# Heads 0 and 1 scored as the other six, from forget sums that are turned earlier and in column quarters

## The chip, the cores and the metric

The kernel runs on the eight cores of one Trainium2 chip, each with its own share of the work and no exchange between them. The time is that of the slowest core, in device microseconds (us). A core's engines are named as in the profile: PE (matrix unit; PEld are its weight loads), DVE (vector), ACT (scalar), POOL (GpSimd), and SP, which only issues transfers. Each runs its own list of instructions in order, and they meet at semaphores.

## What is computed

One step of a hybrid layer: x becomes x + W_out(concat[forgetting attention, short convolution]), for a prompt of 1024 frames and for 64 new frames of a running stream with 1024 cached ones. The part that the change touches is the attention:

```python
def fox_attention(q, k, v, c_q, c_k, q_pos, k_pos):
    s = jnp.einsum('bqhd,bkhd->bhqk', q, k, preferred_element_type=jnp.float32) * ATTN_SCALE
    decay = jnp.transpose(c_q, (0, 2, 1))[..., :, None] - jnp.transpose(c_k, (0, 2, 1))[..., None, :]
    s = jnp.where(k_pos[None, :] <= q_pos[:, None], s + decay, NEG)
    p = jax.nn.softmax(s, axis=-1)
    return jnp.einsum('bqhk,bkhd->bqhd', p.astype(v.dtype), v)
```

c is the running sum of log sigmoid of a projected value, one row for each of the 8 heads of 64 channels. c_q is the same for a whole row of a softmax and drops out, so what a score needs beside q.k is -c_k, here called the forget sums.

## The kernel before

Each core computes the keys, values and forget values of all 1024 prompt frames (or the new ones) in eight tiles of 128 frames (`chunk_whole`), and, for its own 128 frames and 10 new ones, 24 blocks of the other projections (`own(0)` to `own(23)`). Then come the scores and softmax of the sample (the new frames), and of heads 0 to 7 of the prompt, with the output projection between them.

Products of float32 precision are made of a high and a low part. A score of head i is q_hi.k_hi + q_hi.k_lo + q_lo.k_hi. The tile `kt[:, i, :]` has the high keys of head i on one half of the 128 partitions and the low ones on the other, and `qp_hi` has q_hi on both, so that one matmul of 128 rows gives two of the three products. The third takes `qp_lo`, with q_lo on the half of the high keys.

For heads 2 to 7 the tile `kd(i)` has a copy of the high keys on one half and the forget sums of all heads on 16 rows of the other, which are zero elsewhere. There `qp_lo` holds ones at the head's rows. So q_lo.k_hi and the forget sums come out of one matmul (L1344). `kd(i)` is filled by transfers from on-chip memory to on-chip memory: `load_kd(p)` (L447 to L453) issues four for the pair of heads 2p and 2p+1, after POOL has cleared the half (L800). Heads 0 and 1 have no such tile: their scores take three matmuls for each of two column halves of 512, the third with a selector `sel` and the sums `neg_ct` (L1341, L1342). Both forms end in one matmul that adds the causal mask (L1346).

The forget sums come out of a chain of small DVE instructions (L1023 to L1035, the last sets `neg_c_made`). They lie with frames on partitions, as 17 tiles of 128 frames by 16 (8 heads, a high and a low part), and must be turned to 16 rows of frames. PE does that (`turn_c`, L1287) in five groups of up to four tiles, each group into one bank: three groups after `own(23)`, two more after the scores against the cached keys (L1302), since banks 0 and 1 are used twice. DVE and ACT copy each group to `neg_ct` (L1051, L703).

Orders are written by hand. PE has, at the place of the change: own(19), own(20), the last `turn_k`, own(21), own(22), own(23), 9 turns, the cached scores, 8 turns, `score_sample` (L1315 to L1320), score(0), score(1), `turn_sample` (L1364, which needs the exponentials of the sample), the first half of `weigh_sample` (L1376), turn_p(0) (L1358), score(2), the second half of `weigh_sample`, turn_p(1), score(3) and so on. DVE takes a maximum for each of the nine score sets (L1055 for the sample, L1061), ACT the exponentials (L707, L716). All transfers are issued by SP into one queue, in the order of its list.

## Time and profile before

| | before |
|---|---|
| median of 3 runs | 211.66 us (210.87 to 212.23) |
| the profiled execution | 210.67 us; its slowest core (core 3) spans 208.7 us, the cores 206.3 to 208.7 us |
| busy: PE / DVE / ACT / POOL | 96% / 55% / 43% / 9% of the span |
| the chain that ended last | PE 89%, DVE 3%, DMA 3% |
| granted clock of PE | 0.992 to 1.000 of full speed |

A timeline row has the start of a group of instructions, how long the group lasts, the engine, the line, what it writes and reads, the count, and in square brackets how long the engine had stood still before it and what ended that. One `pe.matmul` of float32 data shows as two MATMULs in the trace, a transpose as one. All rows are of core 3.

### The profile page before, as it was taken

The numbers are of one execution on the slowest core, as the hardware profiler recorded it, in microseconds if no ns is written. First come the engines' busy times: TensorE is split into PE (matmuls) and PEld (weight loads), VectorE is DVE, ScalarE is ACT, GpSimd is POOL, SyncE is SP. The second block draws the span as 40 slices with busy tenths as digits, with TensorE's granted clock in tenths as the row PEclk, the third lists the DMA queues.
The fourth block names the chain that finished last, engine by engine and source line by source line (L and its number), as shares of the span: only waits on it lengthen the run. The fifth ranks groups of instructions, "written<-read, shape, count | busy, mean of one in ns | idle before, by whom it ended". The sixth has DMA issues, their size and how long they took to land.

```text
span 208.7 us, 3863 instructions; the slowest of 8 cores (206.3 to 208.7 us)
## 1 busy us (share of the span) xinstructions
PE 200.5 (96%) x1539; PEld 191.1 (92%) x1539; DVE 115.0 (55%) x276; ACT 89.3 (43%) x168; POOL 19.0 (9%) x34
## 2 busy tenths in 40 slices
PE   8689999999999999999999999999999799999994
PEld 8589999999999999999999999999976668889993
DVE  0278549616527224695623840156856779885442
ACT  2375727465513334430437242671238363633400
POOL 3000600000000000000000002003007030001033
PEclk9969999999999999999999999999999999999999
DMA  5999896999994545055462230993998888120003
GB/s 83 273 338 309 274 310 138 315 274 332 306 357 166 203 113 190 1 203 143 159 200 104 101 105 0 245 357 108 292 305 266 182 261 193 24 80 0 3 0 110
DMA packets 13394, 38.72 MB, mean 186 GB/s; under 512 B 1888, under 2 KB 4064, under 8 KB 13248
## 3 DMA queue, kind: packets, MB, share of 16 engines
q1 hardware_dynamic: 13376, 38.47, 59.7%
q8 instruction: 12, 0.20, 0.4%
q14 instruction: 6, 0.05, 0.1%
HBM read 35.14 MB, written 1.37 MB: 175 GB/s over the span
## 4 chain that ended last, share of the span: by engine, by line
PE 89%; DVE 3%; DMA 3%; issue 1%; ACT 1%; SPq 0%; POOLq 0%; ACTq 0%
PE ps L1199 22%; PE ps L1158 15%; PE ps L1160 15%; PE ps L1159 15%; PE ps L1411 7%; PE ps L1396 4%; DMA xr<-in_x_tiles 3%; PE ps L1358 3%; PE ps L1189 2%; PE ps L1339 1%; DVE neg_max L1061 1%; PE ps L1287 1%; PE ps L1344 1%; PE ps L1302 1%; DVE prob L1068 1%
## 5 line engine op out<-in xcount | busy, mean ns | idle before, releaser
L1158 PE MATMUL ps<-w_hi,xh 128*128 128x320 f32 (+1 forms) x192 | 64.0, 333 | 2.6 <-DVE xh L828 2.0
L1160 PE MATMUL ps<-w_hi,xh 128*128 128x320 f32 (+1 forms) x192 | 62.0, 323 | 0.0
L1159 PE MATMUL ps<-w_lo,xh 128*128 128x320 f32 (+1 forms) x192 | 62.0, 323 | 0.0
L1158 PEld LDWEIGHTS ps<-w_hi,xh 128*128 128x128 f32 x192 | 36.7, 191 | 3.0 <-DVE w_lo L833 3.0
L1159 PEld LDWEIGHTS ps<-w_lo,xh 128*128 128x128 f32 x192 | 36.7, 191 | 0.0
L1160 PEld LDWEIGHTS ps<-w_hi,xh 128*128 128x128 f32 x192 | 36.6, 191 | 0.0
L1199 PE MATMUL ps<-ho,ring 128*128 128x138 f32 (+1 forms) x240 | 30.4, 281 | 0.0
L1199 PEld LDWEIGHTS ps<-ho,ring 128*128 128x128 f32 x240 | 29.7, 189 | 0.0
L1199 PE MATMUL ps<-ho,w_raw 128*128 128x138 f32 (+1 forms) x144 | 18.5, 281 | 0.0
L1199 PEld LDWEIGHTS ps<-ho,w_raw 128*128 128x128 f32 x144 | 18.0, 189 | 0.0
L833 DVE SCALAR_TENSOR_TENSOR w_lo<-w_raw,small_f,w_hi 128x1032 fp32r<-128x1032 f32 (+2 forms) x9 | 11.0, 1235 | 12.3 <-ACT w_hi L556 12.3
L874 DVE TENSOR_TENSOR kt<-ps,kt 64x512 fp32r<-64x512 f32 x16 | 11.0, 688 | 7.4 <-ACT kt L613 7.1
L716 ACT ACTIVATE prob<-ps,neg_max 128x1024 f32<-128x1024 f32 x8 | 8.9, 1118 | 14.2 <-DVE neg_max L1061 14.2
L613 ACT CAST kt<-ps 64x512 fp32r<-64x512 f32 x16 | 9.3, 579 | 10.2 <-PE ps L1189 10.1
L556 ACT ACTIVATE w_hi<-w_raw,small_f 128x1032 fp32r<-128x1032 f32 (+2 forms) x9 | 9.6, 1064 | 9.2 <-DMA w_raw<-in_w_kvf 9.0
L602 ACT ACTIVATE v_sb<-ps,x_inv 128x384 f32<-128x384 f32 x8 | 4.6, 577 | 19.9 <-PE ps L1160 19.9
L823 DVE TENSOR_TENSOR xh<-xr,xh 128x1024 fp32r<-128x1024 f32 (+1 forms) x8 | 9.3, 1158 | 4.2 <-ACT xh L548 4.1
L791 POOL TENSOR_TENSOR z_sq<-z_sq 128x138 f32<-128x138 f32 x3 | 1.3, 446 | 102.8 <-ACT z_sq L682 102.5
L1061 DVE TENSOR_REDUCE neg_max<-ps 128x1 f32<-128x1024 f32 x8 | 9.8, 1219 | 0.4 <-PE ps L1346 0.4
L563 ACT ACTIVATE xt<-xt 128x1024 f32<-128x1024 f32 x8 | 8.4, 1047 | 2.7 <-DMA xt<-in_x_rows 2.7
L548 ACT CAST xh<-xr 128x1024 fp32r<-128x1024 f32 (+1 forms) x8 | 8.0, 994 | 2.9 <-DMA xr<-in_x_tiles 2.9
L1358 PE MATMUL ps<-squares_f,prob 128*128 128x128 f32 x64 | 8.5, 275 | 0.4 <-DVE prob L1068 0.4
(188 smaller groups left out, 268.3 us busy)
## 6 DMA issues: line engine op xcount, KB each, us to landing
ring<-in_w_blocks SPq DMA_DIRECT2D x20, 512.0 KB, 5.5
w_raw<-in_w_blocks SPq DMA_DIRECT2D x12, 512.0 KB, 5.5
w_raw<-in_w_kvf SPq DMA_DIRECT2D x8, 516.0 KB, 10.1
xt<-in_x_rows SPq DMA_DIRECT2D x8, 512.0 KB, 4.6
xr<-in_x_tiles SPq DMA_DIRECT2D x6, 512.0 KB, 5.8
ckt<-in_cached_kt SPq DMA_DIRECT2D x2, 1024.0 KB, 10.0
cv<-in_cached_v SPq DMA_DIRECT2D x1, 2048.0 KB, 11.7
kd_a<-kt SPq DMA_DIRECT2D x4, 256.0 KB, 3.4
```

The source lines that it names most:

```text
L556: act.activation(w_hi[:, k, c0:c1], w_raws[k % RAWS][:, c0:c1], ACT.Copy, scale=gx[:, k:k + 1]).then_inc(w_high_made if c1 == KVF else w_f ...
L613: ins = act.copy(kt[r, odd:NH:2, t * P:(t + 1) * P], bank[r])
L823: dve.tensor_tensor(v[:, ks, 1, :], x_raw(p)[:, ks, :], v[:, ks, 0, :].bitcast(F32), ALU.subtract).then_inc(x_low_made, 1)
L833: dve.scalar_tensor_tensor(out=w_lo[:, k, c0:c1], in0=w_raws[k % RAWS][:, c0:c1], scalar=gx[:, k:k + 1], in1=w_hi[:, k, c0:c1].bitcast(F32 ...
L874: ins = dve.tensor_tensor(kt[other, odd:NH:2, cols], bank[r], kt[r, odd:NH:2, cols].bitcast(F32), ALU.subtract)
L1061: dve.tensor_reduce(neg_max[:, i:i + 1], ps[:, s:s + 2, :].rearrange("p b n -> p (b n)"), AX, ALU.max, negate=True).then_inc(max_made, 1)
L1158: pe.matmul(out, a_hi, b_hi_, start=first, stop=False)
L1159: pe.matmul(out, a_hi, b_lo_, start=False, stop=False)
L1160: return pe.matmul(out, a_lo, b_hi_, start=False, stop=last)
L1199: m = pe.matmul(out, w[:, k, :], ho[:, k, cols], start=k == 0, stop=k == KD - 1)
L1358: m = pe.transpose(ps[:, 5 + g, n * P:(n + 1) * P], prob[:, i % 2, b * P:(b + 1) * P], ident)
L1411: m = pe.matmul(ps[:, bank, 0:YC], w[:, n % 2, k, :], src[:, k, :], start=k == 0, stop=k == CJ - 1)
```

## The change

Heads 0 and 1 get a tile of the other heads' kind, `kd_c`, in the second half of `pt`. `load_kd` is split: the keys wait for nothing in it, the sums wait for POOL's clearing. SP issues the transfers for heads 0 and 1 behind block 26's load and ahead of the stores of keys and values; the keys once the last tile's keys are split (`kt_low_made`), the sums once DVE has copied groups 0 and 1. The selector `sel` and the two matmuls that used it are gone. The 17 tiles of forget sums are turned in one go after own(21), two own blocks sooner: the last tile by a transpose into bank 1, the other 16 by plain matmuls with the identity, four groups side by side in the four column quarters of bank 0, so that group g comes out on partitions 32g to 32g+15. The copies to `neg_ct` follow their new places.

Left out of the diff below: the removal of `sel` and its semaphore, one more `kd_loaded` semaphore, and the two calls of `take_c` for groups 1 and 4 after own(23) on DVE.

```diff
@@ -207,7 +206,9 @@
         sums_end = spot[0]
         pt_s = put("pt_s", [P, PB + 1, P], F32)
         prob = put("prob", [P, 2, SEQ], F32)
+        pt_at = spot[0]
         pt = put("pt", [P, 2, PB, 2, P], F32)
+        kd_c = region(pt_at + PB * 2 * P * 4, spot[0])[0]("kd_c", [P, 2, SEQ], F32R)
 
         assert spot[0] <= x_at + KD * 2 * P * 4
         o_s = put("o_s", [P, P], F32)
@@ -393,14 +393,20 @@
 
         def kd(i):
 
-            return kd_a[:, i - 2, :] if i < 6 else kd_b[:, i - 6, :]
-
-        C_GROUPS = [(8, 12, 0, False), (12, 16, 1, True), (16, 17, 2, False), (0, 4, 0, True), (4, 8, 1, True)]
+            return kd_c[:, i, :] if i < 2 else kd_a[:, i - 2, :] if i < 6 else kd_b[:, i - 6, :]
+
+        C_GROUPS = [(0, 4, True), (4, 8, True), (8, 12, False), (12, 16, True), (16, 17, False)]
         S_BANK = 5
 
         def c_taken(g):
-            dve = C_GROUPS[g][3]
-            return (c_taken_dve if dve else c_taken_act), sum(C_GROUPS[n][3] == dve for n in range(g + 1))
+            dve = C_GROUPS[g][2]
+            order = [0, 1, 3] if dve else [4, 2]
+            return (c_taken_dve if dve else c_taken_act), order.index(g) + 1
+
+        def c_turned_at(g):
+            s0, s1, _ = C_GROUPS[g]
+            rows = slice(QUAD * g, QUAD * g + 2 * NH) if g < CJ else slice(0, 2 * NH)
+            return ps[rows, 0 if g < CJ else 1, 0:(s1 - s0) * P]
 
         program = ctx.enter_context(nc.Block())
 
@@ -446,11 +452,22 @@
 
             def load_kd(p):
 
-                for odd, (r, other) in enumerate(HALVES):
+                load_kd_keys(p)
+                load_kd_sums(p)
+
+            def load_kd_keys(p):
+
+                for odd, (r, _) in enumerate(HALVES):
                     i = 2 * p + odd
-                    sp.wait_ge(kd_cleared, i - 1)
-                    sp.dma_start(kd(i)[r, :].bitcast(F32), kt[r, i, :].bitcast(F32)).then_inc(kd_loaded[p - 1], 16)
-                    sp.dma_start(kd(i)[other.start:other.start + 2 * NH, :].bitcast(F32), neg_ct[0:2 * NH, 0:SEQ].bitcast(F32)).then_inc(kd_loaded[p - 1], 16)
+                    sp.dma_start(kd(i)[r, :].bitcast(F32), kt[r, i, :].bitcast(F32)).then_inc(kd_loaded[p], 16)
+
+            def load_kd_sums(p):
+
+                for odd, (_, other) in enumerate(HALVES):
+                    i = 2 * p + odd
+                    sp.wait_ge(kd_cleared, i + 1)
+                    sp.dma_start(kd(i)[other.start:other.start + 2 * NH, :].bitcast(F32), neg_ct[0:2 * NH, 0:SEQ].bitcast(F32)).then_inc(
+                        kd_loaded[p], 16)
 
             sp.dma_start(small_f[:, :], small).then_inc(small_loaded, 16)
             load_w(0)
@@ -504,6 +521,11 @@
             sp.wait_ge(chunk_made, 3 * NT)
             sp.dma_start(cv[:, :, :], cached_v).then_inc(cache_v_loaded, 16)
             load_block(NOWN + 2)
+            sp.wait_ge(kt_low_made, PB)
+            load_kd_keys(0)
+            sp.wait_ge(*c_taken(0))
+            sp.wait_ge(*c_taken(1))
+            load_kd_sums(0)
             sp.wait_ge(k_gained, 2)
             sp.dma_start(k_own, k_out[:, :]).then_inc(k_stored, 16)
             sp.wait_ge(vf_taken, NT)
@@ -517,8 +539,8 @@
             sp.dma_start(lf_new, lf[0:NS, NEW, :]).then_inc(lf_stored, 16)
             sp.wait_ge(cache_scored, 2)
             sp.wait_ge(kt_low_made, PB)
-            sp.wait_ge(*c_taken(3))
-            sp.wait_ge(*c_taken(4))
+            sp.wait_ge(*c_taken(0))
+            sp.wait_ge(*c_taken(1))
             load_kd(1)
             load_kd(2)
             for b in range(NOWN + 4, NOWN + NOUT - 1):
@@ -696,11 +718,10 @@
             kt_high(LAST)
 
             def take_c(g):
-                s0, s1, bank, dve = C_GROUPS[g]
-                if not dve:
-                    act.wait_ge(c_turned, g + 1)
-                    act.wait_ge(c_cleared, 1)
-                    act.copy(neg_ct[0:2 * NH, s0 * P:s1 * P], ps[0:2 * NH, bank, 0:(s1 - s0) * P]).then_inc(c_taken_act, 1)
+                s0, s1, _ = C_GROUPS[g]
+                act.wait_ge(c_turned, 1 if g == CJ else 2)
+                act.wait_ge(c_cleared, 1)
+                act.copy(neg_ct[0:2 * NH, s0 * P:s1 * P], c_turned_at(g)).then_inc(c_taken_act, 1)
 
             def soft_sample():
                 act.wait_ge(max_made, 1)
@@ -729,7 +750,7 @@
                 act.wait_ge(att_put, j + 1)
                 act.activation(a_sq[:, j, :], att_t[:, j, :], ACT.Square).then_inc(a_squared, 1)
 
-            for g in (0, 2):
+            for g in (4, 2):
                 take_c(g)
             act.wait_ge(block_taken, NOWN)
             act.activation(ga[:, :, :], ga[:, :, :], ACT.Silu).then_inc(gates_made, 1)
@@ -794,11 +815,12 @@
 
             pool.wait_ge(chunk_made, 3 * NT)
             pool.memset(neg_ct[:, :].bitcast(F32), 0.0).then_inc(c_cleared, 1)
-            for i in range(2, NH):
-                pool.wait_ge(*((cache_scored, 2) if i < 6 else (cache_weighed, 2)))
-                pool.wait_ge(*((kd_cleared, i - 2) if i > 2 else (c_cleared, 1)))
+            for i in range(NH):
+                if i >= 2:
+                    pool.wait_ge(*((cache_scored, 2) if i < 6 else (cache_weighed, 2)))
+                pool.wait_ge(*((kd_cleared, i) if i else (c_cleared, 1)))
                 pool.memset(kd(i)[HALVES[i % 2][1], :].bitcast(F32), 0.0).then_inc(kd_cleared, 1)
-            pool.wait_ge(kd_cleared, NH - 2)
+            pool.wait_ge(kd_cleared, NH)
             fold(a_sq, a_folded, a_squared)
             for n in range(NOUT - 1):
 
@@ -978,8 +1000,8 @@
                         for odd, (r, _) in enumerate(HALVES):
                             dve.tensor_tensor(qp_lo[r, odd:NH:2, :], q_f[r, :, 0:P], qp_hi[r, odd:NH:2, :].bitcast(F32), ALU.subtract)
                         for odd, (_, other) in enumerate(HALVES):
-                            first_of = sel_s[0:HD, QUAD + odd * QS:P:QUAD].bitcast(F32)
-                            ins = dve.tensor_copy(qp_lo[other, 2 + odd:NH:2, :], first_of.unsqueeze(2).to_broadcast([HD, CJ - 1, P]))
+                            first_of = sel_s[0:HD, odd * QS:P:QUAD].bitcast(F32)
+                            ins = dve.tensor_copy(qp_lo[other, odd:NH:2, :], first_of.unsqueeze(2).to_broadcast([HD, CJ, P]))
                         ins.then_inc(q_ready, 1)
                     take_block(b)
                     kt_low(p - 1)
@@ -1034,21 +1056,18 @@
             link(dve.tensor_copy(neg_c2[:, :, :, 0].bitcast(F32R), neg_c[:, :, :]))
             dve.tensor_tensor(neg_c2[:, :, :, 1], neg_c[:, :, :], neg_c2[:, :, :, 0], ALU.subtract).then_inc(neg_c_made, 1)
 
+            def take_c(g):
+                s0, s1, _ = C_GROUPS[g]
+                dve.wait_ge(c_turned, 2)
+                dve.wait_ge(c_cleared, 1)
+                dve.tensor_copy(neg_ct[0:2 * NH, s0 * P:s1 * P], c_turned_at(g)).then_inc(c_taken_dve, 1)
+
             take_block(21)
             kt_low(LAST)
-            for half in range(2):
-                first_of = sel_s[:, half * QS:half * QS + 1].bitcast(F32)
-                ins = dve.tensor_copy(sel[:, half, :], first_of.to_broadcast([P, P]))
-            ins.then_inc(sel_made, 1)
+            take_c(0)
+            take_c(1)
             take_block(22)
             take_block(23)
-
-            def take_c(g):
-                s0, s1, bank, by_dve = C_GROUPS[g]
-                if by_dve:
-                    dve.wait_ge(c_turned, g + 1)
-                    dve.wait_ge(c_cleared, 1)
-                    dve.tensor_copy(neg_ct[0:2 * NH, s0 * P:s1 * P], ps[0:2 * NH, bank, 0:(s1 - s0) * P]).then_inc(c_taken_dve, 1)
 
             def top_sample():
                 dve.wait_ge(scored, 1)
@@ -1278,22 +1295,22 @@
             own(20)
             turn_k(LAST)
             own(21)
-            own(22)
-            own(23)
-
-            def turn_c(g):
-                s0, s1, bank, _ = C_GROUPS[g]
-                for s in range(s0, s1):
-                    m = pe.transpose(ps[0:2 * NH, bank, (s - s0) * P:(s - s0 + 1) * P],
-                                     neg_c2[:, s, :, :].rearrange("p h n -> p (h n)"), ident)
+
+            def turn_c():
+                turned = lambda s: neg_c2[:, s, :, :].rearrange("p h n -> p (h n)")
+                pe.transpose(ps[0:2 * NH, 1, 0:P], turned(NB - 1), ident).then_inc(c_turned, 1)
+                for n in range(CJ):
+                    for g in range(CJ):
+                        m = pe.matmul(ps[QUAD * g:QUAD * g + 2 * NH, 0, n * P:(n + 1) * P], turned(CJ * g + n), ident, start=True, stop=True)
                 m.then_inc(c_turned, 1)
 
             pe.wait_ge(neg_c_made, 1)
             pe.wait_ge(q_ready, 1)
             pe.wait_ge(vf_taken, NT)
             pe.wait_ge(k_taken, 2 * NT)
-            for g in range(3):
-                turn_c(g)
+            turn_c()
+            own(22)
+            own(23)
 
             pe.wait_ge(kt_low_made, PB)
             for half in (1, 0):
@@ -1302,13 +1319,9 @@
                     m = pe.matmul(ps[j * QUAD:(j + 1) * QUAD, S_BANK + half, :], qs[:, j, :], ckt[:, j, half * 512:(half + 1) * 512],
                                   start=True, stop=True)
                 m.then_inc(cache_scored, 1)
-            for g in (3, 4):
-                pe.wait_ge(*c_taken(g - 3))
-                turn_c(g)
-
             def score_sample():
 
-                for g in (0, 1, 2):
+                for g in (4, 2, 3):
                     pe.wait_ge(*c_taken(g))
                 for half in range(2):
                     c0 = (NEW + 1) * P + half * 512
@@ -1321,27 +1334,21 @@
 
             def score(i):
                 if i == 0:
-                    pe.wait_ge(sel_made, 1)
                     pe.wait_ge(q_ready, 2)
                     pe.wait_ge(kt_low_made, PB)
                     pe.wait_ge(*c_taken(3))
-                    pe.wait_ge(*c_taken(4))
                 elif i == 1:
                     pe.wait_ge(block_taken, NOWN)
                 else:
 
                     pe.wait_ge(exp_made, i)
-                    pe.wait_ge(kd_loaded[i // 2 - 1], 64)
+                pe.wait_ge(kd_loaded[i // 2], 64)
                 for half in range(2):
                     out = ps[:, score_bank(i) + half, :]
                     cols = slice(half * 512, (half + 1) * 512)
 
                     pe.matmul(out, qp_hi[:, i, :], kt[:, i, cols], start=True, stop=False)
-                    if i < 2:
-                        pe.matmul(out, qp_lo[:, i, :], kt[:, i, cols], start=False, stop=False)
-                        pe.matmul(out, sel[:, i, :], neg_ct[:, cols], start=False, stop=half == 0)
-                    else:
-                        pe.matmul(out, qp_lo[:, i, :], kd(i)[:, cols], start=False, stop=half == 0)
+                    pe.matmul(out, qp_lo[:, i, :], kd(i)[:, cols], start=False, stop=half == 0)
 
                 m = pe.matmul(out[:, 512 - P:512], ident_b[:, :], future_b[:, :], start=False, stop=True)
                 m.then_inc(scored, 1)
```

On PE, the place from the last three own blocks to the first matmuls of score(0), before:

```order
L1199 MATMUL ps<-ho,ring 128x138 x24
L1287 MATMUL ps<-squares_f,neg_c_117 16x128 x9
L1302 MATMUL ps<-ckt,qs 32x512 x8
L1287 MATMUL ps<-squares_f,neg_c_117 16x128 x8
L1315 MATMUL ps<-neg_ct,sel_s 128x512 x2
L1318 MATMUL ps<-kt_new,qs 32x64 x4
L1319 MATMUL ps<-neg_ct,sel_s 128x64
L1320 MATMUL ps<-mask_s_b,ident_b 128x64
L1339 MATMUL ps<-kt,qp_hi 128x512
L1341 MATMUL ps<-kt,qp_lo 128x512
L1342 MATMUL ps<-neg_ct,sel 128x512
```

and now:

```order
L1216 MATMUL ps<-ho,ring 128x138 x8
L1301 MATMUL ps<-squares_f,neg_c_116 16x128
L1304 MATMUL ps<-squares_f,neg_c_116 16x128 x16
L1216 MATMUL ps<-ho,ring 128x138 x16
L1319 MATMUL ps<-ckt,qs 32x512 x8
L1328 MATMUL ps<-neg_ct,sel_s 128x512 x2
L1331 MATMUL ps<-kt_new,qs 32x64 x4
L1332 MATMUL ps<-neg_ct,sel_s 128x64
L1333 MATMUL ps<-mask_s_b,ident_b 128x64
L1350 MATMUL ps<-kt,qp_hi 128x512
L1351 MATMUL ps<-kd_c,qp_lo 128x512
```

All turns stand between own(21) and own(22), and a half of score(0) has two matmuls where it had three.

On SP, the transfers from the cached values (`cv`) to the first for heads 2 and 3, before:

```order
L505 DMA cv<-in_cached_v 128x4096
L445 DMA w_raw<-in_w_blocks 128x1024
L508 DMA out_k_own<-k_sq 128x512
L510 DMA out_v_own<-v_sb 128x512
L445 DMA w_raw<-in_w_blocks 128x1024
L512 DMA y_out<-in_x_own 128x8x138
L514 DMA out_last_u<-u_last 128x16
L516 DMA out_lf_own<-lf 128x8
L517 DMA out_lf_new<-lf 64x8
L452 DMA kd_a<-kt 64x1024
L453 DMA kd_a<-neg_ct 16x1024
```

and now:

```order
L522 DMA cv<-in_cached_v 128x4096
L451 DMA w_raw<-in_w_blocks 128x1024
L462 DMA kd_c<-kt 64x1024 x2
L469 DMA kd_c<-neg_ct 16x1024 x2
L530 DMA out_k_own<-k_sq 128x512
L532 DMA out_v_own<-v_sb 128x512
L451 DMA w_raw<-in_w_blocks 128x1024
L534 DMA y_out<-in_x_own 128x8x138
L536 DMA out_last_u<-u_last 128x16
L538 DMA out_lf_own<-lf 128x8
L539 DMA out_lf_new<-lf 64x8
L462 DMA kd_a<-kt 64x1024 x2
```

Four transfers, and the waits of SP ahead of them, stand between block 26's load and the stores; for a later pair of heads the two transfers of keys now go ahead of the two of sums.

## Rows read from the trace of the kernel before

**Rows 1.** From the page: its first line, and the chain that ended last by engine.

```profile
span 208.7 us, 3863 instructions; the slowest of 8 cores (206.3 to 208.7 us)
...
PE 89%; DVE 3%; DMA 3%; issue 1%; ACT 1%; SPq 0%; POOLq 0%; ACTq 0%
```

**Rows 2.** Stretches of 2 us: busy us of PE, PEld, DVE, ACT, POOL; clock, DMA share, GB/s.

```profile
170.00:172.00 2.00, 1.49 (x12) 0.91 (x12) 1.29 (x4) 1.79 (x4) 0.63 (x1) 1.00 1.02 383
172.00:174.00 2.00, 2.00 (x24) 1.79 (x21) 1.95 (x6) 0.80 (x1) 0.00 (x0) 1.00 1.09 311
```

**Rows 3.** Timeline of PE, own(21) to score_sample.

```profile
148.39 5.81 PE L1199 MATMUL ps<-ho,ring 128*128 128x138 f32 x48
154.03 1.15 PE L1287 MATMUL ps<-squares_f,neg_c 128*16 128x128 f32 x9
155.11 1.92 PE L1302 MATMUL ps<-ckt,qs 128*32 128x512 f32 x16
156.96 1.04 PE L1287 MATMUL ps<-squares_f,neg_c 128*16 128x128 f32 x8
157.76 0.71 PE L1315 MATMUL ps<-neg_ct,sel_s 128*128 128x512 f32 x2
```

**Rows 4.** Timeline of PE, scores and what follows them.

```profile
159.03 0.47 PE L1339 MATMUL ps<-kt,qp_hi 128*128 128x512 f32 x1
...
162.09 1.04 PE L1364 MATMUL ps<-squares_f,p_s 128*128 128x128 f32 x8
...
166.22 0.48 PE L1339 MATMUL ps<-kt,qp_hi 128*128 128x512 f32 x1
...
167.39 1.08 PE L1376 MATMUL ps<-cv,pt_s 128*32 128x128 f32 x32
```

**Rows 5.** Timeline of DVE: forget sums, last low keys, own(23) taken, head 0's maximum.

```profile
150.47 0.30 DVE L1035 TENSOR_TENSOR neg_c<-neg_c,neg_c 128x136 f32<-128x136 f32 x1
...
151.02 1.39 DVE L874 TENSOR_TENSOR kt<-ps,kt 64x512 fp32r<-64x512 f32 x2
...
154.23 0.30 DVE L885 COPY ga<-ps 128x138 f32<-128x138 f32 x1 [1.09 <-PE ps L1199]
...
160.76 1.23 DVE L1061 TENSOR_REDUCE neg_max<-ps 128x1 f32<-128x1024 f32 x1 [0.43 <-PE ps L1346]
```

**Rows 6.** Timeline of ACT: from the gates' table to the sample's exponentials.

```profile
155.49 1.28 ACT L735 ACT_TABLE_LOAD   x1
...
159.31 0.20 ACT L737 ACTIVATE warm<-eps_c 128x1 f32<-128x1 f32 x1
160.36 1.17 ACT L707 ACTIVATE p_s<-ps,neg_max 128x1088 f32<-128x1088 f32 x1 [0.85 <-DVE neg_max L1055]
```

**Rows 7.** Timeline of SP's queue: start and us of an issue.

```profile
146.26 0.33 SPq L445 DMA_DIRECT2D w_raw<-in_w_blocks  x1
...
149.99 6.20 SPq L514 DMA_DIRECT2D out_last_u<-u_last  x1
...
159.44 0.51 SPq L452 DMA_DIRECT2D kd_a<-kt  x1
...
162.16 0.58 SPq L453 DMA_DIRECT2D kd_a<-neg_ct  x1
```

**Rows 8.** Issue to landing of block 26's load alone (issued 146.26).

```profile
DMA to landing us min/median/max: 10.6/10.6/10.6
```

**Rows 9.** Last two block loads ahead of kd_b's transfers: issues, landings.

```profile
L445 SPq DMA_DIRECT2D ring<-in_w_blocks x2: 428/442/457, 166.8 to 167.3; - x2
...
DMA to landing us min/median/max: 5.9/6.9/8.0
```

**Rows 10.** The last transfer of kd_b, issued 171.6 behind those loads: to landing.

```profile
DMA to landing us min/median/max: 6.3/6.3/6.3
```

**Rows 11.** Landings by tile: kd_a's eight; then y_out's (its load, issued 148.7, is longest).

```profile
DMA to landing us min/median/max: 3.2/3.3/3.8
...
DMA to landing us min/median/max: 1.8/1.8/12.7
```

More of the change, by code:

```diff
@@ L198, in build @@
         cv = put("cv", [P, PB, AD], F32)
-        sel = put("sel", [P, 2, P], F32R)
         neg_ct = put("neg_ct", [P, NB * P], F32R)
@@ L243, in build @@
         residual_loaded = sem("residual_loaded")
-        kd_loaded = [sem(f"kd_loaded_{i}") for i in range(1, NH // 2)]
+        kd_loaded = [sem(f"kd_loaded_{i}") for i in range(NH // 2)]
         k_stored = sem("k_stored")
@@ L300, in build @@
         neg_c_made = sem("neg_c_made")
-        sel_made = sem("sel_made")
         cache_scored = sem("cache_scored")
@@ L1089, in put_z @@
                 dve.tensor_tensor(y_out[:, n, :], ps[:, Z_BANKS[n], 0:YC], y_out[:, n, :], ALU.add).then_inc(out_z_put, 1)
-            take_c(1)
             take_c(3)
-            take_c(4)
             top_sample()
```

## The prediction

> **What bounds the kernel now.** The page comes first: the chain that ended last is PE's for 89% of a span of 208.7 us [rows 1]. Next, PE's busy time in stretches of 2 us: the reader is to see that PE is idle for 0.51 us in 170 to 172 and not at all in 172 to 174 [rows 2]. So what the change gains or loses before 172 stands at the end almost in full, less what falls into that idle time. Then the timelines of PE, DVE and ACT around the turned sums [rows 3 to 6], and last the queue of SP with its landings [rows 7 to 11], since heads 0 and 1 now wait for transfers.
>
> **PE from the end of own(21) to score_sample.** Three own blocks fill 148.39 to 154.03, 1.88 us each, so own(21) ends at 150.27. From there to 157.76 PE does two own blocks (3.76), nine turns (154.03 to 155.11, 1.08), the cached scores (1.85) and eight turns (0.80): 7.49 us [rows 3]. Now the turns come first, and they need the forget sums, which DVE ends at 150.77 [rows 5]. With 0.1 for the semaphore PE stands still from 150.27 to 150.85: a new wait of 0.58. Two own blocks, the cached scores and all scores stand behind it. One transpose is 0.12. The 16 plain matmuls in column quarters are in no row; the nearest is the first half of weigh_sample's kind, 16 matmuls of 128x32 on 128 columns in four quarters, 32 instructions in 1.08 us [rows 4]. Own matmuls, which use the whole width, take 5.64/48 = 0.118 each; 32 of them in line would be 3.8 us. I take 1.08, since that row has the shape and the quarters, and keep 3.8 for a rival. Turns end at 152.05, the own blocks at 155.81, the cached scores at 157.66: 0.10 earlier than now. Five banks' waits disappear, the stall takes most of it back.
>
> Against this stands a rule of the Trainium skill (TensorEngine Tiling (Array Packing), Key Properties): changing the tiling mode, not just the tile, drains the engine. The new order goes into quarters and back once more than the old. By that rule the sum is that of the rival on draining below; the row of 32 in 1.08 us, which itself stands between matmuls over the full width, leaves little room for it.
>
> **ACT's cover is used up.** The gates wait for own(23), which now ends 1.78 later. DVE has its copy 0.50 us after the block's end (154.23 + 0.30 - 154.03) [rows 5]: 156.31. Table load, two gates, table load and warming take 155.49 to 159.51, 4.02 [rows 6]: ready at 160.33. The sample's maximum would be there at 160.26, its exponentials start at 160.36 now. So they start where they do now, and nothing of the 0.10 is left on this path; ACT's 0.85 of idle time ahead of them [rows 6] was the cover.
>
> **DVE and POOL.** The selector's two copies go. Groups 0 and 1 are copied behind the low keys, which end at 151.02 + 1.39 = 152.41 [rows 5], and are done near 153.8; group 3 stays ahead of the sample's maximum and fits between own(23)'s copy (156.3) and 157.66. POOL clears the new tile right behind neg_ct, long before it is filled. Cost: nothing on the path. The eighth of `qp_lo` for heads 0 and 1 is written in the sixth tile, when PE has whole chunks ahead of it: nothing. One extra pair of heads costs SP four issues at about 0.6 [rows 7].
>
> **Scores 0 and 1.** Two scores with seven matmuls run from 159.03 to 162.09: 3.06. One with five runs from 166.22 to 167.39, 1.17 [rows 4]; two are 2.34, which is 0.72 less. But they now wait for kd(0). Its keys can be issued at 152.4, its sums at 153.8. Ahead of them in the queue lie cv and block 26, which lands at 146.26 + 10.6 = 156.9 [rows 7, 8]. What four such transfers take behind a block load is seen once: the third load of [rows 9], issued 167.3, lands at 175.3; the last of kd_b lands at 171.6 + 6.3 = 177.9 [rows 10], 2.6 behind it. So kd(0) lands at 159.5. Lower bound: 3.3 after an issue near 154.5, as kd_a's [rows 11], 157.8, no wait at all. Upper bound: 6.3 after it, 160.8. I take 159.5, since the queue is as full as in that row. score(0) then starts at 159.6, and turn_sample at 159.6 + 2.34 = 161.94 against 162.09: 0.15 gained. The sample's exponentials (160.36 + 1.17 and 0.1) allow 161.63, so this step can gain 0.46 at most. Head 0's maximum moves from 160.76 [rows 5] to 160.9; it is needed only behind the sample's copies.
>
> **Scores 2 and on.** kd(0) goes ahead of seven transfers. SP gets to the first of these 1.3 us behind 153.8, needs some 4.2 for seven issues at 0.6, and stands at kd(1) near 159.4, as now (159.44 [rows 7]). In the queue all are 2.6 us later: y_out from 148.7 + 12.7 = 161.4 [rows 11] to 164.0, and kd(1), which now lands at 162.16 + 3.3 = 165.5, to 164.0 + 2.6 = 166.6. score(2) would want it at 166.22 - 0.15 = 166.1 and starts 0.5 late; PE's 0.51 of idle time between 170 and 172 [rows 2] takes that. Later transfers have 7 us of slack and more. Bounds for kd(1): 165.5 (not late) and the blocked case below.
>
> **Sum.** -0.15 us, between -0.46 and +1.2 with kd(0) at 160.8. Against the profiled execution's 210.67 this is 210.5. The median of the runs, 211.66, lies 0.99 above that execution; with the same offset the forecast is 211.5 us.
>
> **Rivals.**
> 1. *Stores hold up kd(1)* (slower). The issue of last_u's store stood for 6.20 us, from 149.99 [rows 7], with the big loads ahead of it. If it stands as long in its new place, near 157.9, SP comes to kd(1) 5.7 later, at 165.1, issues the last of it 2.7 later and sees it land at 167.8 + 3.3 = 171.1. score(2) is 5.0 late, 0.5 falls into idle time: +4.4 with the forecast's gain, 216.0. It decides from the point where kd(1) lands past 166.6. For it: the same store, the same y_out load ahead. Against it: the stall ended at 156.2, just as the backlog of cv ran out (block 26 lands at 156.9), and the issue now comes after that. Chance 0.10. The Trainium skill (DMA: Bandwidth & Descriptors, Queues, rings and completion order) says that each engine takes its descriptors in ring order, by which every transfer put ahead delays those behind it; the 2.6 us above agree.
> 2. *kd(0) late*: landing at 160.8 puts turn_sample at 163.2, +1.2, 212.9. Chance 0.16.
> 3. *kd(0) early*, by 159.0: -0.46, 211.2. For it: the stores no longer compete with block 26. Chance 0.20.
> 4. *Draining*: two more switches, bounded by the whole length of a first matmul, 0.47 each [rows 4], put own(23)'s end at 156.75, ACT's readiness at 161.3 and turn_sample at 162.55: +0.5, 212.2. Chance 0.08.
> 5. *Quarters don't overlap*: 3.8 in place of 1.08, +2.7 for own(23), ACT ready at 163.0, turn_sample at 164.3, +2.2, 213.9. Against it: [rows 4]. Chance 0.04.
> 6. *Gain by another way*, over 1% (queue relief all along): nothing in the rows speaks for it. Chance 0.04.
>
> **Numbers.** The forecast has 0.38. 1% is 2.1 us, about what a measurement of this kernel tells from no change. Faster by more: 0.04. Within: 0.38 + 0.16 + 0.20 + 0.08 = 0.82. Slower: 0.10 + 0.04 = 0.14. The range goes from the early case less the spread of the runs (211.2 - 0.8 = 210.4) to the late one with half of it (212.9 + 0.5 = 213.4); the blocked stores, the turns without overlap and the sixth case, 0.18 together, lie outside.
>
> **What would show it.** PE idle near 0.6 us ahead of the turns; the 32 quarter instructions in about 1.1 us; score_sample near 157.7; ACT's last warming ending near 160.3; kd(0)'s last landing near 159.5 and score(0) starting then, with idle time of PE ahead of it; turn_sample near 161.9; last_u's issue short; kd(1) landed by 166.6; the end of PE's work 0.1 to 0.5 earlier. The prediction is wrong if kd(1) lands much later than 166.6, or if the turns take over 2 us.

## The result, and the profile after the change

The changed kernel takes 216.67 us (median of 4 runs, 216.03 to 218.27), the kernel before 211.34 us beside it (210.87 to 212.23): a ratio of 1.0262, 95% interval 1.0221 to 1.0304. It is 2.6% slower. The forecast was 211.5 us, the range ended at 213.4. All ratios and times here and below are of fast runs: in a slow state, which some executions of any of these kernels fall into, the cores of a die show a lower clock and the time is some 10% longer or more.

The page of the changed kernel: the span, the busy times, PE's granted clock in 40 slices, and the chain that ended last by engine. The profiled execution takes 216.03 us, and the cores' spans go from 209.6 to 213.8 us.

```profile
span 213.8 us, 3892 instructions; the slowest of 8 cores (209.6 to 213.8 us)
...
PE 200.1 (94%) x1551; PEld 190.1 (89%) x1551; DVE 114.4 (54%) x274; ACT 89.2 (42%) x168; POOL 20.8 (10%) x36
...
PEclk9969999999999999999999999999999969999998
...
PE 84%; DMA 7%; DVE 4%; POOL 2%; ACT 1%; issue 1%; SPq 0%; POOLq 0%
```

As in the prediction, kd(p) stands for the four transfers of the heads 2p and 2p+1. The share of transfers in the chain went from 3% [rows 1] to 7%, and late in the span there is a slice with the clock at six tenths. PE's timeline (core 2, the slowest) says which transfer it is. It answers to [rows 3, 4]:

```profile
150.90 0.28 PE L1301 MATMUL ps<-squares_f,neg_c 128*16 128x128 f32 x1 [0.39 <-DVE neg_c L1057]
151.10 1.07 PE L1304 MATMUL ps<-squares_f,neg_c 128*16 128x128 f32 x32
152.10 4.03 PE L1216 MATMUL ps<-ho,ring 128*128 128x138 f32 x32
156.06 1.92 PE L1319 MATMUL ps<-ckt,qs 128*32 128x512 f32 x16
157.91 0.73 PE L1328 MATMUL ps<-neg_ct,sel_s 128*128 128x512 f32 x2
...
159.01 0.48 PE L1350 MATMUL ps<-kt,qp_hi 128*128 128x512 f32 x1
...
161.85 1.09 PE L1371 MATMUL ps<-squares_f,p_s 128*128 128x128 f32 x8 [0.56 <-ACT p_s L728]
...
165.18 1.09 PE L1365 MATMUL ps<-squares_f,prob 128*128 128x128 f32 x8 [0.38 <-DVE prob L1087]
169.47 0.47 PE L1350 MATMUL ps<-kt,qp_hi 128*128 128x512 f32 x1 [3.20 <-DMA kd_a<-neg_ct]
170.65 1.56 PE L1383 MATMUL ps<-cv,pt_s 128*32 128x128 f32 x32
...
175.50 0.28 PE L1462 MATMUL ps<-squares_f,o_s 128*128 128x128 f32 x1
...
177.59 0.48 PE L1350 MATMUL ps<-kt,qp_hi 128*128 128x512 f32 x1
```

Up to turn_sample (161.85, before 162.09) all goes about as forecast. Then PE stands still for 3.20 us ahead of score(2), until the last transfer of kd(1) lands. Every core waits there: 1.95, 1.48, 3.20, 3.29, 1.56, 2.04, 3.82 and 2.94 us on cores 0 to 7. score(0) waits for kd(0) on core 0 alone, 0.26 us.

The spans differ by 5.1 us, and it comes in three pieces. score(2) starts 3.25 later than before (169.47 against 166.22). score(4) starts 4.09 later (177.59 against 173.50). From there to the last store the distance stays; the store itself then takes 1.0 longer. The middle piece, 0.84, is a loss and a gain together. The gain is the idle time of 0.51 that PE had before at L1455, the row that answers to L1462 above, which now has no bracket:

```profile
171.36 0.33 PE L1455 MATMUL ps<-squares_f,o_s 128*128 128x128 f32 x1 [0.51 <-ACT o_s L751]
```

The loss, some 1.35, has its reason in the windows of 1 us (busy us of PE, PEld, DVE, ACT and POOL; granted clock; DMA share; GB/s):

```profile
168.00:169.00 1.00, 0.00 (x0) 0.00 (x0) 0.48 (x1) 0.00 (x0) 0.00 (x0) 1.00 0.79 156
...
170.00:171.00 1.00, 1.00 (x17) 0.64 (x19) 0.25 (x1) 0.00 (x0) 0.00 (x0) 1.00 1.04 324
171.00:172.00 1.00, 1.00 (x28) 0.75 (x19) 0.98 (x1) 0.00 (x0) 0.00 (x0) 0.54 1.05 377
172.00:173.00 1.00, 1.00 (x14) 0.48 (x11) 0.00 (x0) 0.99 (x1) 0.72 (x1) 0.50 1.01 369
173.00:174.00 1.00, 1.00 (x6) 1.00 (x6) 0.13 (x1) 0.47 (x3) 0.88 (x2) 0.50 1.07 324
```

PE is idle in 168 to 169, resumes at 169.47, and from about 171 to 174.5 it is granted half its clock, the level of 1.2 GHz. The same 8 turns of prob take 1.94 us there (L1365 at 172.72) and 1.09 at full clock.

SP's queue, with the start and length of each issue, answers to [rows 7]:

```profile
152.50 1.17 SPq L462 DMA_DIRECT2D kd_c<-kt  x2
153.96 1.51 SPq L469 DMA_DIRECT2D kd_c<-neg_ct  x2
155.52 0.58 SPq L530 DMA_DIRECT2D out_k_own<-k_sq  x1
156.14 0.43 SPq L532 DMA_DIRECT2D out_v_own<-v_sb  x1
156.61 0.44 SPq L451 DMA_DIRECT2D w_raw<-in_w_blocks  x1
157.10 0.63 SPq L534 DMA_DIRECT2D y_out<-in_x_own  x1
158.16 0.34 SPq L536 DMA_DIRECT2D out_last_u<-u_last  x1
158.56 1.02 SPq L538 DMA_DIRECT2D out_lf_own<-lf  x1
159.63 0.59 SPq L539 DMA_DIRECT2D out_lf_new<-lf  x1
160.39 1.13 SPq L462 DMA_DIRECT2D kd_a<-kt  x2
161.56 1.82 SPq L469 DMA_DIRECT2D kd_a<-neg_ct  x2
```

And the landings by tile, for kd_c (that is kd(0)), kd_a and y_out, beside [rows 11]:

```profile
DMA to landing us min/median/max: 3.6/3.8/4.2
...
DMA to landing us min/median/max: 4.3/5.2/6.9
...
DMA to landing us min/median/max: 1.7/1.8/9.2
```

kd(0) is quick. But SP had stood still until 152.50, and everything behind its new waits then went out in one bunch, kd(1)'s four transfers last. These take 5.2 to 6.9 us to land, where no transfer of kd_a took over 3.8 before. y_out, issued 8.4 us later than before, at 157.10, lands at 166.3, where it landed at 161.4 before. It does so behind the keys that were issued 3.3 later and landed at 165.6. The Trainium skill (DMA: Bandwidth & Descriptors, Queues, rings and completion order) says that completion is not in the order of issue; these two landings agree.

### The profile page after: what moved, and what is told of

Same layout as the page of the kernel before. It is cut to its first block, busy times and chain, and to the rows that moved or that the text cites. A ratio compares the mean times of both kernels' runs of the same rounds, so it can differ in the third digit from the quotient of the medians.

```text
span 213.8 us, 3892 instructions; the slowest of 8 cores (209.6 to 213.8 us)
## 1 busy us (share of the span) xinstructions
PE 200.1 (94%) x1551; PEld 190.1 (89%) x1551; DVE 114.4 (54%) x274; ACT 89.2 (42%) x168; POOL 20.8 (10%) x36
## 4 chain that ended last, share of the span: by engine, by line
PE 84%; DMA 7%; DVE 4%; POOL 2%; ACT 1%; issue 1%; SPq 0%; POOLq 0%
PE ps L1216 19%; PE ps L1175 14%; PE ps L1176 14%; PE ps L1177 14%; PE ps L1418 7%; PE ps L1403 4%; DMA xr<-in_x_tiles 4%; PE ps L1365 3%; DMA kd_a<-neg_ct 3%; POOL kd_a L822 2%; PE ps L1206 1%; PE ps L1350 1%; PE ps L1351 1%; PE ps L1319 1%; PE ps L1383 1%
## 5 line engine op out<-in xcount | busy, mean ns | idle before, releaser
L1350 PE MATMUL ps<-kt,qp_hi 128*128 128x512 f32 x16 | 7.0, 439 | 3.2 <-DMA kd_a<-neg_ct 3.2
L1365 PE MATMUL ps<-squares_f,prob 128*128 128x128 f32 x64 | 9.3, 293 | 0.4 <-DVE prob L1087 0.4
```

The source lines that it names most:

```text
L1365: m = pe.transpose(ps[:, 5 + g, n * P:(n + 1) * P], prob[:, i % 2, b * P:(b + 1) * P], ident)
```

## The experiments

The disputed stretch is best measured from the start of the cached scores, which all kernels have. Each row is a mean over the eight cores of one profiled execution, in us. The wait is PE's ahead of score(2).

| kernel | kd(0) landed | y_out landed | kd(1) issued | kd(1) landed | score(2) starts | wait |
|---|---|---|---|---|---|---|
| before | - | 5.51 | 4.34 | 10.26 | 11.12 | 0 |
| e5, before again | - | 5.17 | 4.34 | 10.33 | 11.12 | 0 |
| after | 2.19 | 9.26 | 4.35 | 12.61 | 12.75 | 2.54 |
| e6, after again | 2.26 | 10.45 | 4.59 | 13.21 | 13.34 | 3.13 |
| e1, all behind kd(2) | 3.05 | 13.88 | 1.99 | 8.45 | 10.67 | 0 |
| e2, no kd(0) | - | 6.76 | 2.90 | 10.17 | 10.50 | 0.39 |
| e3, y_out behind | 2.14 | 15.38 | 3.03 | 9.55 | 10.19 | 0.19 |
| e4, k and v behind | 2.64 | 7.28 | 3.30 | 10.37 | 10.74 | 0.48 |
| e9, old order in pairs | 2.48 | 10.42 | 4.42 | 13.33 | 13.47 | 3.24 |
| e12, by need | 1.80 | 14.70 | 3.05 | 9.22 | 9.97 | 0 |

In the new form score(2) would start at 9.97 if nothing held it (e12). Before, it started at 11.12 and kd(1) landed 0.86 ahead of it.

**Both kernels again, and the early turns alone (e5, e6, e7).** e5 and e6 are unchanged kernels. e7 is the kernel before with the turns moved and put in quarters, heads 0 and 1 and SP's list as they were:

```diff
+            turn_c()
             own(22)
             own(23)
-            for g in range(3):
-                turn_c(g)
```

> The kernel before once more, for its profile beside the others' on one chip: no wait of PE for kd(1), the last y store landing 1.8 to 2.1 us after its issue, a ratio of 0.995 to 1.005 to itself. If the last store lands 2.7 us or later here too, the 0.9 us of the changed kernel's end belong to the session and not to the change.

> The changed kernel once more, since the first four experiments came out 1 us lower than expected of them as a body. If it is the kernel: 216 to 217 again, waits of 1.5 us or more for kd(1) on all cores. If the session sets the speed of the transfers: 213.5 to 215, with waits of 0.5 to 2.5 us.

> One part alone: the kernel before with the forget sums turned behind own(21) in column quarters, heads 0 and 1 scored as before, SP's list as before. By the prediction's first step: a wait for the forget sums of 0.4 to 0.6 us, the turns 1.2 us, score_sample within 0.2 us of where it was; 0 to 0.2 us faster, ratio 0.998 to 1.002. If going into quarters and back drains PE at a cost, or ACT's gates come late: 0.3 to 0.6 us slower. If the last store's landing of 2.7 us or more hangs on this part, it shows here.

Measured: e5 0.9996 (0.9971 to 1.0021), e6 1.0268 (1.0224 to 1.0312), e7 0.9988 (0.9967 to 1.0009). All three came out as expected. So the loss repeats, and the turns are not its cause, though two cores of e7 wait 0.42 and 0.38 us for kd(1). In e7 (core 2) the 32 quarter instructions start at 148.78 and the next block at 149.78, the same 1.00 us as in the changed kernel.

**Which transfer makes kd(1) late (e1 to e4).** e1 moves the load of y_out and the stores of k_own, v_own, last_u and lf behind kd(2). e3 moves y_out alone and e4 k_own and v_own alone. e2 leaves kd(0)'s transfers out and keeps SP's waits ahead of them, so its results are wrong: heads 0 and 1 lack their forget sums and a part of their products. The edit of e3, the others alike:

```diff
             load_block(NOWN + 3)
-            sp.dma_start(y_out[:, :, :], x_own[:, :, HALO:HALO + YC]).then_inc(residual_loaded, 16)
...
             load_kd(1)
             load_kd(2)
+            sp.dma_start(y_out[:, :, :], x_own[:, :, HALO:HALO + YC]).then_inc(residual_loaded, 16)
```

> The changed kernel with one move in SP's list: the stores of keys and values, the load of y_out, and the stores of last_u and lf go behind the transfers of kd(1) and kd(2); kd(0) and block 27's load stay ahead. Theory Q (kd(1) is late because these seven transfers, held back until kd(0) is issued, now move at the same time as kd(1)): kd(1) lands by 165, PE's wait of 3.2 us ahead of score(2) is gone, the granted clock stays at 1.00 in 165 to 178, and the time is 4 to 5 us below the changed kernel's: 211.5 to 212.5. Theory B (kd(0)'s own 640 KB are what delays kd(1)): a wait of 1.5 us or more stays, 214 or above. Theory W (the new order within a pair, keys, keys, sums, sums, and its waits for POOL is what delays kd(1)): the wait stays as it is, 216 to 217.

> The changed kernel without the four transfers of kd(0), SP's waits ahead of them kept; heads 0 and 1 are scored against a cleared tile, so their forget sums and a part of their products are left out. Theory Q: kd(1) is still late, since the seven transfers still start at 154 and later; the wait ahead of score(2) is 1 to 3 us, the time 213.5 to 216. Theory B: no wait, and with the clock kept 211 to 211.5. Theory W: the wait stays, 216. Apart from these: in the changed kernel the last y store lands 2.7 to 2.9 us after its issue on all cores, against 1.8 to 2.1 before. If that hangs on how many transfers went before it in the queue, it is 1.8 to 2.1 again here, and all figures are 0.9 lower.

> The changed kernel with the load of y_out alone moved behind kd(1) and kd(2). Theory Q with y_out as its core (its load is 1024 pieces of 552 bytes and took 9.2 us from 157.1, the latest of the seven): kd(1) lands near 165.5, at most 0.3 us of wait are left, 211.8 to 212.8. If it is bytes alone, whichever they are, 565 of some 1650 KB are gone: the wait falls by a third to 2 us, 214.5 to 215.5. Theory B or W: 215.5 or above.

> The changed kernel with the stores of keys and values alone (512 KB, in pieces of 2 KB) moved behind kd(1) and kd(2). If it is bytes alone, the wait falls as much as with y_out moved: 214.5 to 215.5. If y_out's small pieces are the core of it, the wait stays at 2.5 to 3.2 us and the time at 216 to 217.

Measured: e1 1.0117 (1.0050 to 1.0184), e2 1.0129 (1.0035 to 1.0223), e3 1.0103 (1.0015 to 1.0191), e4 1.0130 (1.0029 to 1.0231). Each takes about half of the loss away or more, and no two can be told apart by their times. The expectations met only part of this. e1 lies 0.6 us above the 211.5 to 212.5 that were forecast. e2 was to come out at 213.5 or more if the bunched transfers are to blame and at 211.5 or less if kd(0)'s bytes are; it takes 212.97, between the two. e3's 212.32 is what was forecast for y_out as the core, but that would have left e4 at 216 or more, and e4 takes 213.07.

The table shows what they share. Against the changed kernel, kd(1) is issued 1 to 2.4 us sooner and lands 6.5 to 7.3 after its first issue, where it took 8.3. So it is no single transfer: whichever part goes, the wait nearly does, though in e2 and e3 a single core still waits some 1.5 us. e1 has a price of its own: kd(0) lands at 3.05, and score(0) waits for it on cores 2, 5 and 7 (0.73, 1.73 and 1.80 us), with the clock at half behind the two longer waits; e4 has it too on three cores (0.22 to 1.21).

**The order within a pair (e9, e10).** The change also issues both heads' keys ahead of both sums. e9 is the changed kernel with the old order, e10 the kernel before with the new one:

```diff
-                load_kd_keys(p)
-                load_kd_sums(p)
+                for odd, (r, other) in enumerate(HALVES):
+                    i = 2 * p + odd
+                    sp.wait_ge(kd_cleared, i + 1)
...
```

> The changed kernel with the old order within a pair of heads: clearing awaited, keys, sums, keys, sums. If the new order (keys, keys, sums, sums) is a part of kd(1)'s lateness, its last landing comes 0.7 us or more sooner after the start of the cached scores than the changed kernel's 12.6 to 13.2, and the time is 0.5 us or more less. Theory Q with B (SP issues and moves too much ahead of kd(1)): the same landing within 0.5 us, ratio 1.022 to 1.030. If the late landing of the last y store (2.7 us or more on all cores) hangs on the new order, it falls to 1.8 to 2.1 and the time by 0.9 us.

> The kernel before with the new order within a pair (keys, keys, sums, sums) and nothing else. kd(1) has 0.9 us of slack there, so no wait of PE is expected and a ratio of 0.997 to 1.003. If the last y store's late landing hangs on that order, the tail grows from 2.0 to 2.9 us and the ratio is 1.003 to 1.006.

Measured: e9 1.0280 (1.0231 to 1.0329), with waits of 1.66 to 5.18 us; e10 0.9999 (0.9970 to 1.0029), without any. Both are as expected; the order within a pair plays no part.

**The order of the list (e11, e12).** e11 puts kd(0) behind the stores of keys and values, block 27 and y_out. e12 orders the list by need: cv, kd(0), k_own and v_own, kd(1), kd(2), then y_out, blocks 26 and 27 and the small stores.

```diff
             sp.dma_start(v_own, v_sb[:, OWN, :]).then_inc(v_stored, 16)
-            load_block(NOWN + 3)
+            sp.wait_ge(cache_scored, 2)
+            load_kd(1)
+            load_kd(2)
             sp.dma_start(y_out[:, :, :], x_own[:, :, HALO:HALO + YC]).then_inc(residual_loaded, 16)
+            load_block(NOWN + 2)
+            load_block(NOWN + 3)
```

> The changed kernel with the stores of keys and values, block 27 and the load of y_out issued where they were before, ahead of SP's wait for the last keys, and kd(0) behind them; last_u and lf behind kd(0). The same bytes as in the changed kernel, another order. kd(0) then queues behind y_out, which landed 5.5 us after the start of the cached scores before, and 2.6 us or more behind it: 8 us, so score(0) waits for some 5 us. kd(1) is issued right behind it and lands near 11 to 12, but it is wanted later too, so there is little second wait. Forecast: 4.5 to 6.5 us above before, no better than the changed kernel; this tells that the sum of transfers in this window is what is too much, whichever of them comes first.

> The changed kernel with SP's list put in the order of need: cv, kd(0), the stores of keys and values, kd(1), kd(2) (each pair in the old order), y_out, blocks 26 and 27, last_u and lf, kd(3), blocks 28 to 31. Block 26 is not wanted for 30 us, so kd(0) lands 1 us or more sooner than in the changed kernel: no wait of score(0) on any core, none of score(2), clock at 1.00. If the last store's late landing stays: ratio 1.000 to 1.005; if it goes with the pair's order: 0.996 to 1.001. The prediction's gain of 0.15 to 0.46 us at turn_sample should be seen in the timeline.

Measured: e11 1.0460 (1.0426 to 1.0495), with 5.65 to 7.45 us of waiting for kd(0) ahead of score(0) and the clock at half on every core around it. That is some 10 us above the kernel before; 4.5 to 6.5 were forecast. PE's row of core 2:

```profile
164.53 0.77 PE L1350 MATMUL ps<-kt,qp_hi 128*128 128x512 f32 x1 [6.21 <-DMA kd_c<-neg_ct]
```

e12 takes 1.0052 (1.0022 to 1.0083), where up to 1.005 was expected if the last store still lands late. Its timeline of PE (core 2) from score(0) to score(2):

```profile
157.28 0.48 PE L1349 MATMUL ps<-kt,qp_hi 128*128 128x512 f32 x1
...
160.12 1.09 PE L1370 MATMUL ps<-squares_f,p_s 128*128 128x128 f32 x8 [0.56 <-ACT p_s L727]
...
163.46 1.09 PE L1364 MATMUL ps<-squares_f,prob 128*128 128x128 f32 x8 [0.38 <-DVE prob L1086]
164.30 0.47 PE L1349 MATMUL ps<-kt,qp_hi 128*128 128x512 f32 x1
```

score(2) follows turn_p(0) with no bracket: no core waits for a copy of keys, and the same bytes move as in the changed kernel. The order of the list alone takes 4/5 of the loss away. (The order within a pair is the old one here too; by e9 that plays no part.) The reader is to see the same [0.56] and [0.38] as in the changed kernel: PE's other waits in this stretch stayed as they were.

**What the slow clock costs (e8).** The wait for kd(1) is filled with 14 matmuls whose result is overwritten:

```diff
+                    if i == 2:
+                        for n in range(14):
+                            pe.matmul(ps[:, score_bank(i), 0:P], ones_f[:, :], ones_f[:, :], start=True, stop=True)
```

> The changed kernel with 14 matmuls of ones (128 columns, some 3.1 us) written to a bank that score(2) overwrites, put between head 0's exponentials and the wait for kd(1): PE works through the wait instead of standing still. If the idle time is what lets the granted clock fall to half for the 2 us behind it, the clock stays at 1.00 on all cores and the slowest core is 0.8 to 1.2 us faster than the changed kernel, while cores that waited 1.5 us gain nothing. If the clock falls for another cause, it falls here too, and the time is that of the changed kernel or up to 0.5 more.

Measured: 1.0174 (1.0123 to 1.0225), 214.86 us, against e6's 1.0268 and 217.05. Core 2's timeline of PE, and then its windows as above:

```profile
166.50 3.29 PE L1347 MATMUL ps<-ones_f 128*128 128x128 f32 x28
169.54 0.48 PE L1353 MATMUL ps<-kt,qp_hi 128*128 128x512 f32 x1
...
172.08 1.09 PE L1368 MATMUL ps<-squares_f,prob 128*128 128x128 f32 x8
```

```profile
170.00:172.00 2.00, 2.00 (x45) 1.30 (x43) 1.17 (x1) 0.00 (x0) 0.11 (x1) 1.00 1.01 410
172.00:174.00 2.00, 2.00 (x21) 1.56 (x14) 1.24 (x4) 1.91 (x4) 1.79 (x2) 1.00 0.98 373
```

score(2) starts at 169.54, as late as in the changed kernel, but the clock stays at 1.00 and the turns of prob take 1.09 in place of 1.94. All eight cores keep 1.00. From the start of score(2) to the end of the kernel they take 42.6 to 42.9 us, those of e6 44.1 to 45.6. So the half clock around the wait is a consequence of the idle time and has a price of its own, 0.9% of the time or some 2 us, where 0.8 to 1.2 had been expected. (The two intervals just touch; what settles it is the stretch behind score(2), shorter on every core.)

**The last 0.5% (e13 to e16).** All kernels that hold the whole change, with DVE's list as the change left it, end 2.8 to 3.1 us after the end of SP's last issue, on every core; before it was 1.9 to 2.3. The queues from the last issue on, of the changed kernel (core 2) and of the one before (core 3), with GB/s in 40 slices of a window of 4.1 us:

```profile
GB/s 0 0 0 0 0 0 0 0 0 194 312 334 312 194 33 80 0 0 0 0 0 0 0 0 0 0 0 0 0 0 0 0 0 0 0 0 0 0 0 0
...
q14 instruction: 1, 0.01, 0.5%
...
out_y_t<-y_out SPq DMA_DIRECT2D x1, 138.0 KB, 2.8
```

```profile
GB/s 0 0 0 0 0 0 0 0 32 237 334 302 291 151 32 0 0 0 0 0 0 0 0 0 0 0 0 0 0 0 0 0 0 0 0 0 0 0 80 0
...
q14 instruction: 1, 0.01, 0.7%
...
out_y_t<-y_out SPq DMA_DIRECT2D x1, 138.0 KB, 1.8
```

One packet of instructions (the 80 in the row) moves 3.9 us after the issue before, when the store has long landed, and 1.5 us after it now, right behind the store's bytes; the store then lands at 2.8. The change has 4 issues more on SP, 2 instructions more on POOL and 2 fewer on DVE (318 against 320 in its whole list). e13 and e14 lengthen SP's and POOL's lists of the kernel before by two instructions each; e15 and e16 are e12 with two small memsets on DVE:

```diff
+            dve.memset(spare[:, 0:1], 0.0)
+            dve.memset(spare[:, 1:2], 0.0)
```

> The kernel before with two more instructions in SP's list (waits that are long fulfilled, ahead of kd(1)); nothing else. The question is the 0.9 us at the end: in the changed kernel a packet of instructions moves 1.5 us behind the last y store's issue, that is during its landing, and in the kernel before 3.8 us behind it. If SP's longer list (104 instructions before, 108 in the changed kernel) is what moves the packet, it moves here: tail 2.8 to 3.1 us on all cores. If it is POOL's or DVE's length, the tail stays at 1.9 to 2.2 on most cores.

> The kernel before with two more POOL instructions (tiny memsets; POOL has 63 before and 65 in the changed kernel). If POOL's length moves the packet of instructions: tail 2.8 to 3.1 us on all cores. Otherwise 1.9 to 2.2 on most.

> The kernel of e12 (list of SP in the order of need) with two more DVE instructions, so that DVE has the 320 of the kernel before and not 318. If DVE's length moves the packet: the tail falls from 2.9 to 1.9 to 2.2 us on most cores, and the time is that of before. Otherwise it stays at 2.8 to 3.1.

> The kernel of e15 (the order of transfers of e12, and two small memsets more on DVE, so that DVE has 320 instructions again), now timed. Theory A: the 0.5% by which e12 stayed above the kernel before (1.0052) is the landing of the last y store, 2.8 us on every core of e12 and about 1.9 us on most cores of e15; then the ratio comes to 0.998 to 1.002, since e15's cores wait for no copy of keys and nothing else is longer. Rival B: the shorter tail of one profiled execution is not that of the timed ones, and the ratio stays at 1.004 to 1.006. Rival C: the early turns and the order of e12 gain something that the tail hid; then it falls under 0.996, with turn_sample 0.3 us or more sooner after the start of the cached scores than the 6.8 us or so of the kernel before.

Measured in one execution each: e13 ends 1.9 to 2.1 us after the last issue and e14 1.9 to 2.1, so two instructions more on SP or on POOL move nothing (the change adds four on SP, which was not tried). e15 ends 1.9 to 2.2 after it on six cores and 2.5 and 2.6 on two. e16, the same kernel timed, takes 1.0003 (0.9980 to 1.0025), with 1.9 to 2.5 us on its cores and spans of 206.4 to 207.6:

```profile
q14 instruction: 1, 0.01, 1.0%
...
out_y_t<-y_out SPq DMA_DIRECT2D x1, 138.0 KB, 1.8
```

That is e16's core 0. So the 0.5% left in e12 was this landing. How DVE's count shifts the packet isn't shown: the landing is long on every core in the ten profiles with 318 and short on most cores in the eight with 320, while in e7, e10, e15 and e16 some cores show 2.3 to 2.8 us from the last issue to the end.

## Why the prediction was wrong, point by point

- **PE up to the cached scores: held.** The wait for the forget sums was 0.39 us (0.58 forecast), the 32 quarter instructions take 1.00 (1.08), score_sample starts at 157.91 (157.66). *Quarters don't overlap* and *Draining* fall. The rule of the Trainium skill (TensorEngine Tiling (Array Packing), Key Properties) on draining shows no cost here: 1.00 us for the turns between two blocks at full width, and 0.9988 in e7; the measurement decides.
- **ACT's cover: missed, without effect.** ACT was ready at 159.23, not 160.33. ACT's timeline:

```profile
152.84 1.28 ACT L756 ACT_TABLE_LOAD   x1
156.50 0.66 ACT L756 ACTIVATE ga<-ga 128x552 f32<-128x552 f32 x1 [2.38 <-DVE ga L907]
...
159.03 0.20 ACT L758 ACTIVATE warm<-eps_c 128x1 f32<-128x1 f32 x1
160.53 1.17 ACT L728 ACTIVATE p_s<-ps,neg_max 128x1088 f32<-128x1088 f32 x1 [1.30 <-DVE neg_max L1074]
```

  The working put the first table load behind the wait for own(23). It runs ahead of that wait, in time that was idle, so the idle time ahead of the sample's exponentials grew to 1.30.
- **Scores 0 and 1: held.** turn_sample starts at 161.85 (161.94 forecast), now released by the sample's exponentials. kd(0) lands at 158.3 on core 2, by 1.2 sooner than forecast: *kd(0) late* falls, *kd(0) early* holds for this step, but the time doesn't follow from it.
- **Scores 2 and on: this is the step that failed.** The forecast had SP at kd(1) near 159.4, y_out landed at 164.0, kd(1) at 166.6, and half a us of lateness that idle time would take. Measured on core 2: 160.39, 166.3 and 169.3. Its first term, SP "as now", missed by 1.0: eleven issues lie between 152.50 and 160.22 with hardly a gap. Its second, y_out's landing, is the term that was sized wrong: the sum moved it 2.6 us back, which is the delay of kd(0) alone, but it moved 4.9 back, from 161.4 to 166.3. By the forecast's own times SP came to the seven transfers behind kd(0) at 155.1, where five of them, y_out's among them (148.7 [rows 11]), had been issued by 150.0 before [rows 7]. They are now issued between 155.5 and 158.2, so kd(1) follows them closely: at its first issue, 160.39, the stores of keys and values have landed (158.9 and 159.4), but the block's load lands at 162.1, y_out at 166.3 and last_u's store at 166.8. Its third term held: kd(1) lands 3.1 us behind y_out, 2.6 forecast, and 2.8 to 3.4 in the mean of the cores in every kernel of the table that has the new list with y_out ahead of kd(1). In the mean of the cores kd(1) lands 2.35 us later after the start of the cached scores, and score(2) wants it 1.15 sooner; the slack between was 0.86. That makes 2.6, and the cores waited 2.54. The upper bound for kd(1) was tied to the blocked store only; a queue that is busy without blocking had none.
- **Rival 1 names the right victim, by another way.** Its 216.0 is near the 216.67 measured, but last_u's issue took 0.34 us, not 6.20. Nothing blocked. Its condition, kd(1) landed past 166.6, was met by the queue's bunching.
- **The price of a wait on PE was too low.** The forecast let PE's idle time of 0.51 absorb lateness, and it did: that wait is gone. But it counted a wait at its own length. Around waits like these the clock falls (0.9% in e6 against e8).
- **The tail was in no term.** It is 0.5% (e12 against e16).

With all three causes gone (e16) the change is worth 1.0003. The 0.15 us that the forecast gave it is less than this can tell: turn_sample and score(2) do come 1.2 and 1.15 us sooner after the start of the cached scores, but these start later, by 0.7 in the forecast and by 1.0 in the mean of the cores (154.84 against 153.81), since all 17 turns and the new wait now lie ahead of them. No version measured beats the kernel before.

What stays open: how kd(1)'s longer landing divides between transfers ahead of it in the queue and bytes that move beside it. Each edit of e1 to e4 changed both.

## What to carry to other kernels

A wait put into a list of transfers doesn't only delay the transfers behind it, it bunches them, and the bunch meets the next deadline: look up what lands with least slack behind it (here 0.86 us) before pricing anything else. Order such a list by when each transfer is wanted; here that alone turned 2.6% into 0.5%, with the same bytes. Price a wait of over 1.4 us on the matrix engine above its own length, since half the clock may come with it.

## What the runs showed that was not expected

- Waits of 1.42 to 4.83 us ahead of score(2) went with a fall of the clock to half on all 16 profiled cores of the changed kernel (after and e6). On core 2 of e6, with 1.42, it was at half until 169.2 (0.70 in the mean of 168 to 170 us) and at 1.00 in 170 to 172. But the length of the wait alone doesn't decide: three cores of other kernels with waits of 1.54 (e3), 1.55 (e2) and 1.66 us (e9) kept 1.00. Nor does the fall have one place: on core 2 of the changed kernel it came 1.6 us after PE had resumed, on cores 3 and 7 1.5 before. The Trainium skill (TensorE: Matmul & The Clock Gate, Part 1: The HAM clock gate) names the same two states, 1.2 and 2.4 GHz; the windows of 0.50 and 1.00 agree.
- A copy from on-chip memory to on-chip memory took 3.6 to 4.2 us to land for kd(0), 5.2 to 6.9 for kd(1) eight us later, when five of the transfers issued ahead of it were still to land.
- One packet of instructions near the last store goes with a landing of 2.8 us in place of 1.8, and with two small instructions more on DVE it is gone on most cores (e12 against e15 and e16).
